# Moving the sample state update from the mLSTM stage into the steps of the first out-projection product

## The chip, the cores and the metric

The kernel runs on one core of one Trainium2 chip. A core has a matrix engine (PE, with its weight loads shown as PEld), a vector engine (DVE), a scalar engine (ACT), GpSimd (POOL), a sync engine (SP) that here only issues transfers, and 16 DMA engines that all queues share. The metric is device time in microseconds (us); lower is better.

## What is computed

One decoder layer on 256 prompt tokens and 8 sample sequences of 4 tokens. A combined input projection feeds an mLSTM branch and a dilated attention branch; both are projected, gated and summed, then come an output projection, a mixture of 32 experts, and a per-layer embedding. The part that matters here, cut from the reference, is the mLSTM state of the samples (8 sequences, 4 heads, a 256 x 256 matrix each) and the first lines of the finish:

```python
def step(carry, inp):            # mLSTM, one chunk
    C, n, m = carry
    ...
    num = einsum('bhjs,bhsd->bhjd', sc, vc) + a_int[..., None] * einsum('bhde,bhje->bhjd', C, qc)
    ...
    C_new = a_c[..., None, None] * C + einsum('bhs,bhsd,bhse->bhde', ws, vc, kc)
    ...
u = sigmoid(ga) * (hA @ w_pa) + sigmoid(gb) * (hB @ w_pb)
h = h + u @ w_o
h = h + moe(rmsnorm(h, norm2), ...)
```

So the old state C of a sample is used twice: the query product reads it (it ends in hA, which the first out-projection `hA @ w_pa` needs), and the update makes C_new, which is only an output.

## The kernel before

`layer` runs as a row of blocks. Inside a block each engine has its own hand-written order and waits on semaphores; between blocks all engines meet. The blocks in question are the mLSTM stage (L943 to L1230), the block of the products (L1313 to L1542) and the expert loop (L1563 to L1842).

**mLSTM stage.** Four heads of the prompt are done first (L992 to L1022), then the samples. The state of sample b is a tile of 1 MB (128 partitions, 4 heads, 2 halves of 256). Three tile buffers `ct[0..2]` are filled by SP at the stage's start (L949), and right behind them the whole first output weight `w_pa` (4 MB) goes to `wa`, a part of `za` (L951). The loop over b (L1042) then does, for each tile: on PE the query product (L1046, 8 matmuls that add into `psN_`), then four pairs of outer products `km` x `wv` into four PSUM banks (L1061); on DVE the masked keys `km` (L1201) and four updates `ct = decay * ct + bank` (L1207); on SP the store of the tile to `C_s` (L958); on ACT the load of tile b+3 into the buffer that the store has left (L1118). After the loop DVE finishes the sample's output (L1209 to L1220), PE turns `zm` and `zw` (L1074, L1079) and DVE writes them to `hAT` (L1225, L1229).

**Products.** `xs_products` (L1293) runs three times: `hAT` with `w_pa` in `wa` (32 matmul steps for the two prompt tiles at L1304, then 32 small ones for the samples at L1309), `hBT` with `w_pb`, and `uT` with `w_o`, which SP loads into `wa` once the first product is done (L1326). DVE first splits the expert biases b1 and b2 (L1457 to L1462), then multiplies each product by its gate (L1466); the second product waits for the first of these. SP, in this order: `w_pb`, router weights, biases, chunks 0 to 2 of expert 0 into `ring`, `w_o`, the embedding weights, chunks 3 to 5, and two chunks of expert 1 into `ahead`.

**Experts.** Each expert's weights are six chunks of 2 MB through the six buffers of `ring`; SP reloads a buffer when PE has counted it used.

Of the kernel before, what the change touches and what calls it, by code (L numbers as in the profile page):

```python
# [34 lines left out]
P = 128  # L35
D = 1024
# [160 lines left out]
def layer(nc, x_prompt, x_sample, cache_k0, cache_v0, cache_k1, cache_v1, cache_k2, cache_v2, w_in, w_pa, w_pb,  # L197
# [9 lines left out]
    def sem(stack, name):  # L207
        return stack.enter_context(nc.semaphore(name))
# [76 lines left out]
    s_wa = sem(front, "s_wa")  # L285
    mid = ExitStack()
# [260 lines left out]
    def CBc(name):  # L547
        o, n = CB_AT[name]
        return cb[:, o:o + n]
# [352 lines left out]
    ct = (ct2[:, 0], ct2[:, 1], xT[:, :, :].rearrange("p k n -> p (k n)")[:, 0:MH * 2 * MD].rearrange("p (h n) -> p h n", h=MH))  # L902
# [3 lines left out]
    wv = qkT_[:, 0, :]  # L906
    upbank = lambda j: (psTR, psSC)[j // 2][:, j % 2, :]
    km = sb(ap, "km", [P, 2, MD])
# [23 lines left out]
    s_ct = [sem(ap, f"s_ct{i}") for i in range(3)]  # L932
    s_cts = [sem(ap, f"s_cts{i}") for i in range(3)]
    s_cq, s_km, s_up, s_upd = (sem(ap, n) for n in ("s_cq", "s_km", "s_update", "s_updated"))
# [8 lines left out]
    with nc.Block() as block:  # L943
        @block.sync
        def _(sp):
            sp.dma_start(nrow[:, :], n_rows).then_inc(s_ld, 16)
            sp.dma_start(ntok[:, :], n_tok).then_inc(s_ld, 16)
            for b in range(3):
                sp.dma_start(ct[b], CT[:, :, b].rearrange("p h k v -> p h (k v)")).then_inc(s_ct[b], 16)  # L949
            sp.wait_ge(s_stored, n_stored[0])  # L950
            sp.dma_start(wa, w_pa[0].rearrange("(k p) n -> p k n", p=P)).then_inc(s_wa, 16)  # L951
            for hd in range(MH):
                sp.wait_ge(s_co, 2 * hd + 2)
                sp.dma_start(C_p[hd].rearrange("(a p) e -> p a e", p=P), cst[:, hd % 2].rearrange("p (a e) -> p a e", a=2)).then_inc(s_cst[hd % 2], 16)
# [8 lines left out]
            for i in range(3):  # L963
                sp.wait_ge(s_cts[i], 16 * len(range(i, NB, 3)))
            for i in range(2):
                sp.wait_ge(s_cst[i], 32 * MH // 2)
            sp.wait_ge(s_stored, n_stored[0])

        @block.tensor
        def _(pe):  # L970
# [71 lines left out]
            for b in range(NB):  # L1042
                pe.wait_ge(s_ct[b % 3], 16 * (b // 3 + 1))
                for half in range(2):
                    for j in range(MH):
                        last = pe.matmul(psN_[32 * j:32 * j + 32, 1, 0:MD], qmm[:, half, b, 32 * j:32 * j + 32],  # L1046
                                         ct[b % 3][:, j, half * MD:(half + 1) * MD],
                                         start=(b == 0 and half == 0), stop=(b == NB - 1 and half == 1))
                last.then_inc(s_cq, 1)
                pe.wait_ge(s_km, b + 1)  # L1050
                for j in range(MH):
                    if b:
                        pe.wait_ge(s_upd, MH * (b - 1) + j + 1)
                    elif j == 0:
                        pe.wait_ge(s_mte, MH + 1)
                        pe.wait_ge(s_mtse, MH)
                    elif j == 2:
                        pe.wait_ge(s_w_, MH + 1)
                        pe.wait_ge(s_co, 2 * MH)
                    for half in range(2):  # L1060
                        last = pe.matmul(upbank(j)[:, half * MD:(half + 1) * MD],  # L1061
                                         km[32 * j:32 * j + 32, b % 2, half * P:(half + 1) * P],
                                         wv[32 * j:32 * j + 32, :], start=True, stop=True)
                    last.then_inc(s_up, 1)

            pe.wait_ge(s_ha, 8)
            pe.wait_ge(s_upd, MH * NB)
# [14 lines left out]
        def _(act):  # L1082
# [43 lines left out]
        def _(dve):  # L1126
# [71 lines left out]
            for b in range(NB):  # L1198
                if b >= 2:
                    dve.wait_ge(s_up, MH * (b - 1))  # L1200
                dve.tensor_scalar(km[:, b % 2, :], zw[:, 1, :], CBc("brow")[:, b:b + 1], KS, ALU.mult, ALU.mult).then_inc(s_km, 1)  # L1201
                dve.wait_ge(s_cq, b + 1)
                for j in range(MH):
# [11 lines left out]
            finish(ntok[:, :], sm1[:, 3:4], SC_(1), zw[:, 3, :])  # L1215
            dve.wait_ge(s_sq, 9)
# [4 lines left out]
            dve.wait_ge(s_cts[2], 32)  # L1221
            for n in range(4):
                dve.wait_ge(s_hat, n + 1)
                t, half = n // 2, n % 2
                dve.tensor_tensor(hAT[:, 4 * half:4 * half + 4, t * P:(t + 1) * P], psTR[:, n % 2, :].rearrange("p (q n) -> p q n", q=4),  # L1225
                                  mnc[:, 4 * half:4 * half + 4].unsqueeze(2).to_broadcast([P, 4, P]), ALU.mult).then_inc(s_hae, 1)
# [47 lines left out]
    work = [selU[:, :, i * E:(i + 1) * E] for i in range(4)]  # L1274
    scratch = sb(ap, "scratch", [P, 3, P])
# [6 lines left out]
    pR = pb(ap, "pR", [P, 512])  # L1282
    s_wb, s_sm = sem(ap, "s_wb"), sem(ap, "s_smallw")
# [9 lines left out]
    def xs_products(pe, xt, kt, wts, first_wait, n0, pX, pX2, s_pa, s_pe_):  # L1293

        for t in range(3):
            if n0 + t >= 3:
                pe.wait_ge(s_pe_, n0 + t - 2)
            for s_ready, value, per_tile in first_wait:
                if t == 0 or per_tile:
                    pe.wait_ge(s_ready, value + per_tile * t)  # L1300
            if t < 2:
                for c in range(2):
                    for k in range(kt):
                        last = pe.matmul(pX[t][:, c, :], xt[:, k, t * P:(t + 1) * P], wts[k][:, c * 512:(c + 1) * 512],  # L1304
                                         start=(k == 0), stop=(k == kt - 1))
            else:
                for k in range(kt):
                    for g in range(4):
                        last = pe.matmul(pX2[32 * g:32 * g + 32, 0:D // 4], xt[:, k, SEQ:TOK], wts[k][:, g * 256:(g + 1) * 256],  # L1309
                                         start=(k == 0), stop=(k == kt - 1))  # L1310
            last.then_inc(s_pa, 1)

    with nc.Block() as block:  # L1313
        @block.sync
        def _(sp):
# [19 lines left out]
            sp.wait_ge(s_wa, 32)  # L1335
# [7 lines left out]
        def _(pe):  # L1343
            xs_products(pe, hAT, KT, wa_, [(s_wa, 16, 0)], 0, pX, pX2, s_pa, s_pe_)
# [14 lines left out]
            xs_products(pe, uT, KT, wa_, [(s_wa, 32, 0), (s_ute, 2, 2)], 6, pX, pX2, s_pa, s_pe_)  # L1359
# [90 lines left out]
        def _(dve):  # L1450
# [4 lines left out]
            gb = (zg[:, 0, D:2 * D], zg[:, 1, D:2 * D], zgw[:, 1, :])  # L1455
            dve.wait_ge(s_b1, 32)
# [407 lines left out]
    with nc.Block() as block:  # L1864
# [10 lines left out]
        def _(pe):  # L1875
# [28 lines left out]
            pe.wait_ge(s_wa, 48)  # L1904
# [121 lines left out]
```

## Time and profile before

| | us |
|---|---|
| median of 3 runs | 1669.16 (1666.66 to 1669.29) |
| the profiled execution | 1662.89 |
| its span, first to last instruction | 1661.1 |
| mLSTM stage, loop over the sample tiles | 494.6 to 547.9 |
| rest of the mLSTM stage | 547.9 to 557.1 |
| first product | 557.1 to 589.8 |
| first matmul of expert 0 | 673.3 |

Over the whole span PE is busy 90%, DVE 39%, ACT 13%, and the page's GB/s line stands at 428 to 429 from slice 18 to slice 37 of 40. The busy shares are averages over stages with different limits, so they are read stage by stage: the view of windows gives each engine's busy time, the granted clock of PE (1.00 is the upper level of 2.4 GHz, 0.50 the lower of 1.2 GHz) and the DMA share in a stretch; the timeline gives single instructions with the idle time before them and what ended it; the DMA view gives, per queue, bytes and the time that its packets took as a share of the 16 engines' time.

### The profile page before, as it was taken

Reading aid. Unit: us, or ns where it says so; the run is one execution under the profiler, and the core shown is the slowest. Engines: PE = TensorE matmul, PEld = TensorE weight load, DVE = VectorE, ACT = ScalarE, POOL = GpSimd, SP = SyncE. Lnnn points to the kernel's source line nnn. Section 1 sums busy time; section 2 is a strip of 40 time slices with the busy share of each in tenths; the row PEclk is TensorE's granted clock in tenths of the full one; section 3 lists DMA queues with packets and bytes.
Section 4 is the critical chain, followed back from the end, with each engine's and each line's share of the span. In section 5 each row is a group of like instructions: output and inputs, shape, how many; then the busy total and the mean of one; then the engine's idle time right before and its main releaser. Section 6 shows DMA issues by size and latency. Waiting matters only on the chain. (4 is left out here: it accounts for less than half of the span.)

```text
span 1661.1 us, 20137 instructions
## 1 busy us (share of the span) xinstructions
PE 1501.5 (90%) x8077; PEld 715.5 (43%) x8077; DVE 652.7 (39%) x1048; ACT 213.0 (13%) x387; POOL 0.3 (0%) x5
## 2 busy tenths in 40 slices
PE   6999999865684799899999999999999999999977
PEld 4777777551552345333333333333333333333333
DVE  5555565354154314233343333323333333333333
ACT  1101110221030001101011111101111110101112
POOL 0000000000000000000000000000000000000000
PEclk9999999987697798999999999999999999999978
DMA  4888889599647663689999999999999999999950
GB/s 166 303 308 311 318 322 357 222 311 429 246 164 278 270 267 127 267 338 429 429 428 428 428 428 428 428 428 429 428 428 428 429 428 428 428 428 428 428 236 29
DMA packets 65928, 574.61 MB, mean 346 GB/s; under 512 B 5940, under 2 KB 8344, under 8 KB 38104
## 3 DMA queue, kind: packets, MB, share of 16 engines
q1 hardware_dynamic: 60840, 565.66, 83.3%
q10 hardware_dynamic: 5040, 8.26, 1.4%
q8 instruction: 37, 0.61, 0.2%
q14 instruction: 11, 0.09, 0.0%
HBM read 560.23 MB, written 67.80 MB: 378 GB/s over the span
## 5 line engine op out<-in xcount | busy, mean ns | idle before, releaser
L1642 PE MATMUL eG<-ring,hBT 128*64 128x512 f32 x1008 | 262.6, 599 | 2.3 <-DMA ring<-w 2.2
L1642 PE MATMUL eL<-ring,hBT 128*64 128x512 f32 x1008 | 259.0, 592 | 0.0
L1684 PE MATMUL eY<-ring,hBT 128*64 128x512 f32 x1024 | 233.9, 598 | 22.0 <-ACT hBT L1724 22.0
L1793 DVE SCALAR_TENSOR_TENSOR h<-eS,rgg,h 128x512 f32<-128x512 f32 (+1 forms) x192 | 135.0, 743 | 209.2 <-PE eS L1668 205.4
L1766 DVE TENSOR_SCALAR xT<-eG 128x512 f32<-128x512 f32 x32 | 22.1, 692 | 302.1 <-PE eL L1642 302.1
L405 PE MATMUL psT<-whi,xhi 128*128 128x512 f32 x336 | 136.9, 407 | 1.2 <-ACT zg L473 1.2
L1642 PEld LDWEIGHTS eL<-ring,hBT 128*64 128x64 f32 x1008 | 72.4, 137 | 143.9 <-issue 143.9
L405 PE MATMUL psT<-whi,xlo 128*128 128x512 f32 x336 | 132.8, 395 | 0.0
L405 PE MATMUL psT<-wlo,xhi 128*128 128x512 f32 x336 | 132.1, 393 | 0.0
L1684 PEld LDWEIGHTS eY<-ring,hBT 128*64 128x64 f32 x1024 | 68.0, 136 | 144.5 <-issue 114.9
L1642 PEld LDWEIGHTS eG<-ring,hBT 128*64 128x64 f32 x1008 | 66.1, 136 | 129.7 <-issue 119.8
L344 DVE CAST whi<-wraw 128x2048 fp32r<-128x2048 f32 x42 | 51.5, 1227 | 122.4 <-PE psT L409 122.4
L345 DVE TENSOR_TENSOR wlo<-wraw,whi 128x2048 fp32r<-128x2048 f32 x42 | 96.3, 2293 | 1.4
L1618 PE MATMUL eA<-zg,selU 128*64 128x512 f32 x396 | 90.6, 592 | 1.7 <-DVE selU L1755 1.7
L1733 ACT ACTIVATE xT<-xT 128x512 f32<-128x512 f32 x32 | 20.2, 631 | 467.8 <-DVE xT L1766 467.8
L1668 PE MATMUL eS<-yS,selT 128*128 128x512 f32 x192 | 72.1, 457 | 3.4 <-DVE yS L1779 2.7
L405 PEld LDWEIGHTS psT<-whi,xhi 128*128 128x128 f32 x336 | 63.1, 188 | 27.3 <-issue 14.8
L405 PEld LDWEIGHTS psT<-whi,xlo 128*128 128x128 f32 x336 | 63.1, 188 | 14.9
L405 PEld LDWEIGHTS psT<-wlo,xhi 128*128 128x128 f32 x336 | 63.3, 188 | 13.2
L1668 PEld LDWEIGHTS eS<-yS,selT 128*128 128x128 f32 x192 | 29.3, 191 | 81.2 <-issue 75.4
L1304 PE MATMUL pX<-za,xT 128*128 128x512 f32 x128 | 56.8, 605 | 0.7 <-PEq L943 0.7
L1618 PEld LDWEIGHTS eA<-zg,selU 128*64 128x64 f32 x396 | 28.4, 137 | 58.1 <-issue 56.0
(407 smaller groups left out, 1274.4 us busy)
## 6 DMA issues: line engine op xcount, KB each, us to landing
ring<-w SPq DMA_DIRECT2D x190, 2048.0 KB, 18.5
wraw<-w_in SPq DMA_DIRECT2D x42, 1024.0 KB, 7.0
k_s<-cache_k SPq DMA_DIRECT2D x8, 2040.0 KB, 10.2
v_s<-cache_v SPq DMA_DIRECT2D x8, 2040.0 KB, 31.8
k_s<-cache_k SPq DMA_DIRECT2D x4, 2032.0 KB, 9.8
v_s<-cache_v SPq DMA_DIRECT2D x4, 2032.0 KB, 9.9
kv<-KT_cache SPq DMA_DIRECT2D x4, 1792.0 KB, 12.5
za<-KT_cache SPq DMA_DIRECT2D x4, 1792.0 KB, 14.6
```

Source lines behind the costliest of these rows:

```text
L344: return (lambda: dve.tensor_copy(high, raw), lambda: dve.tensor_tensor(low, raw, high.bitcast(F32), ALU.subtract))
L345: lambda: dve.tensor_tensor(low, raw, high.bitcast(F32), ALU.subtract))
L405: last = pe.matmul(ps[:, c, :], a[:, k0 + k, t * P:(t + 1) * P], b[:, k, c * 512:(c + 1) * 512], start=(k0 + k == 0 and a is xh and b is w ...
L1304: last = pe.matmul(pX[t][:, c, :], xt[:, k, t * P:(t + 1) * P], wts[k][:, c * 512:(c + 1) * 512], start=(k == 0), stop=(k == kt - 1))
L1618: last = pe.matmul(pA[64 * c:64 * c + 64, :], selU[:, t, 0:CAP], x2[:, t, c * 512:(c + 1) * 512], start=(t == 0), stop=(t == 2))
L1642: last = pe.matmul(ps[64 * hh:64 * hh + 64, :], xgT[:, k % 4, (k // 4) * CAP:(k // 4 + 1) * CAP], src[:, c, col:col + 512], start=False, s ...
L1668: pe.matmul(pSc[c][:, :], selT[:, t * P:(t + 1) * P], yS[:, c, :], start=True, stop=True).then_inc(S["sc"], 1)
L1684: last = pe.matmul(pY[64 * hh:64 * hh + 64, :], acT[:, k % 4, (k // 4) * CAP:(k // 4 + 1) * CAP], ring[:, c, col:col + 512], start=False, ...
L1733: act.activation(sg, glu, ACT.Sigmoid, scale=ALPHA).then_inc(S["sg"], 1)
L1766: dve.tensor_scalar(glu, pG[:, :], LIMIT, None, ALU.min).then_inc(S["glu"], 1)
L1793: dve.scalar_tensor_tensor(out=x, in0=pSc[c][0:R, :], scalar=rgg[0:R, t:t + 1], in1=x, op0=ALU.mult, op1=ALU.add).then_inc(S["acc"], 1)
```

## The change

The mLSTM stage keeps only the query product. SP loads tiles 0 to 5 at the start of the stage (0 and 1 into `ct2`, 2 to 5 into the `za` area that `wa` will use), tiles 6 and 7 when tiles 0 and 1 have been read, and then `w_pa` in four pieces of 1 MB, each once the tile in its place has been read. The keys, `wv`, the decays and the row mask are kept in the free end of `za`. DVE no longer updates there, and its writes of the prompt's `hAT` stand ahead of the last norm of the samples.

In the block of the products ACT loads all eight tiles a second time, into `ring` buffers 1 to 4. PE does the outer products of sample b after step 5 + 3b of the first product, into the banks `pT`, `pR` and `pX2`, and waits after step 31 until DVE has made all 32 updates, since `pX2` is needed next. DVE does keys and updates ahead of the bias splits. SP stores each updated tile ahead of `w_o`; then come `w_o`, chunk 0, and, when all stores have landed, chunks 1 and 2.

```diff
@@ mLSTM stage, SP
-            for b in range(3):
-                sp.dma_start(ct[b], CT[:, :, b].rearrange("p h k v -> p h (k v)")).then_inc(s_ct[b], 16)
             sp.wait_ge(s_stored, n_stored[0])
-            sp.dma_start(wa, w_pa[0].rearrange("(k p) n -> p k n", p=P)).then_inc(s_wa, 16)
+            for b in range(6):
+                if b >= 4:
+                    sp.wait_ge(s_ct[b % 4], 16)
+                sp.dma_start(ct[b], CT[:, :, b].rearrange("p h k v -> p h (k v)")).then_inc(s_ct[b % 4], 16)
...
-            for b in range(NB):
-                sp.wait_ge(s_upd, MH * (b + 1))
-                sp.dma_start(C_s[:, :, b].rearrange("p h k v -> p h (k v)"), ct[b % 3]).then_inc(s_cts[b % 3], 16)
+            for b in range(6, NB):
+                sp.wait_ge(s_cq, b - 5)
+                sp.wait_ge(s_ct[b % 4], 16)
+                sp.dma_start(ct[b], CT[:, :, b].rearrange("p h k v -> p h (k v)")).then_inc(s_ct[b % 4], 16)
+            for i in range(4):
+                sp.wait_ge(s_cq, 3 + i)
+                sp.dma_start(wa[:, 2 * i:2 * i + 2, :],
+                             w_pa[0].rearrange("(k p) n -> p k n", p=P)[:, 2 * i:2 * i + 2, :]).then_inc(s_wa, 16)
...
@@ mLSTM stage, ACT
-            for b in range(3, NB):
-                act.wait_ge(s_cts[b % 3], 16 * (b // 3))
-                act.dma_start(ct[b % 3], CT[:, :, b].rearrange("p h k v -> p h (k v)")).then_inc(s_ct[b % 3], 16)
@@ mLSTM stage, DVE
-            for b in range(NB):
-                if b >= 2:
-                    dve.wait_ge(s_up, MH * (b - 1))
-                dve.tensor_scalar(km[:, b % 2, :], zw[:, 1, :], CBc("brow")[:, b:b + 1], KS, ALU.mult, ALU.mult).then_inc(s_km, 1)
-                dve.wait_ge(s_cq, b + 1)
-                for j in range(MH):
-                    dve.wait_ge(s_up, MH * b + j + 1)
-                    x = ct[b % 3][:, j, :]
-                    n = j * NB + b
-                    dve.scalar_tensor_tensor(out=x, in0=x, scalar=AC[:, n:n + 1], in1=upbank(j), op0=ALU.mult, op1=ALU.add).then_inc(s_upd, 1)
+            dve.tensor_copy(kk, zw[:, 1, :])
+            dve.tensor_copy(decay_, AC)
+            dve.tensor_copy(rows_of, CBc("brow"))
...
+            dve.wait_ge(s_cq, NB)
@@ products, SP
-            for c in range(3):
-                load_chunk(sp, 0, c)
+            for b in range(NB):
+                sp.wait_ge(s_upd, MH * (b + 1))
+                sp.dma_start(C_s[:, :, b].rearrange("p h k v -> p h (k v)"), ctile[b]).then_inc(s_cts, 16)
             sp.wait_ge(s_pa, 3)
             sp.dma_start(wa, w_o[0].rearrange("(k p) n -> p k n", p=P)).then_inc(s_wa, 16)
+            load_chunk(sp, 0, 0)
+            sp.wait_ge(s_cts, 16 * NB)
+            for c in (1, 2):
+                load_chunk(sp, 0, c)
@@ products, PE
+            def beside(step):
+                if step >= 5 and (step - 5) % 3 == 0 and (step - 5) // 3 < NB:
+                    state_update((step - 5) // 3)
+                if step == 4 * KT - 1:
+                    pe.wait_ge(s_upd, MH * NB)
@@ products, ACT
+            for b in range(NB):
+                if b >= 4:
+                    act.wait_ge(s_ct[b % 4], 48)
+                act.dma_start(ctile[b], CT[:, :, b].rearrange("p h k v -> p h (k v)")).then_inc(s_ct[b % 4], 16)
@@ products, DVE
+            for b in range(NB):
+                if b >= 2:
+                    dve.wait_ge(s_up, MH * (b - 1))
+                dve.tensor_scalar(km[:, b % 2, :], kk, rows_of[:, b:b + 1], KS, ALU.mult, ALU.mult).then_inc(s_km, 1)
+                dve.wait_ge(s_ct[b % 4], 32 + 16 * (b // 4 + 1))
+                for j in range(MH):
+                    dve.wait_ge(s_up, MH * b + j + 1)
+                    x, n = ctile[b][:, j, :], j * NB + b
+                    dve.scalar_tensor_tensor(out=x, in0=x, scalar=decay_[:, n:n + 1], in1=upbank[j], op0=ALU.mult, op1=ALU.add).then_inc(s_upd, 1)
             dve.wait_ge(s_b1, 32)
```

`state_update(b)` is the old pair of loops at L1061: wait for `km`, then for each head wait until DVE has read the bank, and two matmuls.

How the rows stand, in three places. PE at the end of the mLSTM stage, before (`mN` is the sum of the query products, `mTR` and `mSC` are the banks of the outer products):

```order
L1037 MATMUL mN<-sv,wt 128x257
L1040 MATMUL mX<-wk,cb 32x256
L1046 MATMUL mN<-ct,qmm 32x256 x8
L1061 MATMUL mTR<-mqkT,km 128x256 x4
L1061 MATMUL mSC<-mqkT,km 128x256 x4
```

and after:

```order
L1042 MATMUL mN<-sv,wt 128x257
L1045 MATMUL mX<-wk,cb 32x256
L1051 MATMUL mN<-ct,qmm 32x256 x16
L1051 MATMUL mN<-za,qmm 32x256 x32
L1051 MATMUL mN<-ct,qmm 32x256 x16
L1063 MATMUL mTR<-ca,zm 128x128 x16
L1068 MATMUL mTR<-ca,zw 128x128 x2
```

The eight query products now follow each other with no outer products between them, and the turns of `zm` follow at once.

PE around the first product, before:

```order
L943 UNCONDITIONAL_BRANCH
L1342 UNCONDITIONAL_BRANCH
L1304 MATMUL pX<-za,xT 128x512 x32
L1309 MATMUL pX<-za,xT 32x256 x32
L1304 MATMUL pX<-wb,hBT 128x512 x3
```

and after:

```order
L944 UNCONDITIONAL_BRANCH
L1331 UNCONDITIONAL_BRANCH
L1286 MATMUL pX<-za,xT 128x512 x6
L1340 MATMUL pT_<-za,ring 128x256 x4
L1340 MATMUL pR<-za,ring 128x256 x2
L1340 MATMUL pX<-za,ring 128x256 x2
L1286 MATMUL pX<-za,xT 128x512 x3
```

The 32 steps are now cut by eight groups of 8 outer products, after 6 steps and then after every third; the sample part (small matmuls of 32x256) comes behind the last five steps.

SP in the block of the products, with its waits, before:

```order
L1317 DMA wb<-w_pb 128x3x1024
L1318 DMA ple<-w_pb 128x1024
L1319 DMA wr<-w_router 128x256
L1320 DMA scratch<-b_router 128x32
L1321 DMA ring<-b 128x1024
L1322 DMA ring<-b 128x512
L1265 DMA ring<-w 128x4096 x3
L1326 DMA za<-w_o 128x8x1024 [waits s_products]
L1328 DMA wb<-w_ple 128x2x1024 [waits s_products]
```

and after:

```order
L1305 DMA ring<-b 128x1024
L1306 DMA ring<-b 128x512
L1309 DMA C_s<-ring 512x1x512 [waits s_updated] x8
L1311 DMA za<-w_o 128x8x1024 [waits s_products]
L1244 DMA ring<-w 128x4096
L1244 DMA ring<-w 128x4096 [waits s_cstates]
L1244 DMA ring<-w 128x4096
L1317 DMA wb<-w_ple 128x2x1024 [waits s_products]
```

The eight stores, each with a wait on DVE, stand where the three chunk loads stood, and the chunk loads stand behind `w_o`.

## Rows read from the trace of the kernel before

**Rows 1.** Windows by stage: us, busy per engine (instructions), granted clock, DMA share, GB/s

```profile
494.60:547.90 53.30, 26.73 (x259) 13.35 (x258) 26.72 (x51) 0.05 (x1) 0.00 (x0) 0.69 0.67 237
...
557.10:589.80 32.70, 32.70 (x128) 14.67 (x128) 5.48 (x6) 0.00 (x0) 0.00 (x0) 0.95 0.71 286
...
673.30:1598.50 925.20, 900.16 (x4088) 321.24 (x4088) 321.50 (x533) 106.70 (x189) 0.00 (x0) 1.00 0.99 421
```

**Rows 2.** Timeline of PE, first matmul of an expert: start us, us, line, idle before

```profile
730.04 0.40 PE L1633 MATMUL eG<-b1hl,bsel 128*128 128x512 f32 x1
...
758.87 0.40 PE L1633 MATMUL eG<-b1hl,bsel 128*128 128x512 f32 x1
...
1540.36 0.40 PE L1633 MATMUL eG<-b1hl,bsel 128*128 128x512 f32 x1
...
1569.73 0.40 PE L1633 MATMUL eG<-b1hl,bsel 128*128 128x512 f32 x1
```

**Rows 3.** Waits of SP's queue, 300 to 1600 us: total us, times, longest us

```profile
SPq L1265 <- PE eL L1642: 426.2, 122, 11.5
```

**Rows 4.** Timeline of DVE, one tile of the loop

```profile
502.07 0.35 DVE L1201 TENSOR_SCALAR km<-zw,cb 128x256 f32<-128x256 f32 x1
503.71 1.41 DVE L1207 SCALAR_TENSOR_TENSOR ct<-ct,colsb,mTR 128x512 f32<-128x512 f32 x2 [1.29 <-PE mSC L1061]
...
506.35 0.35 DVE L1201 TENSOR_SCALAR km<-zw,cb 128x256 f32<-128x256 f32 x1
```

**Rows 5.** Timeline of PE, query products in the loop, 494 to 516 us

```profile
495.10 2.32 PE L1046 MATMUL mN<-ct,qmm 128*32 128x256 f32 x13
...
503.58 1.07 PE L1046 MATMUL mN<-xT,qmm 128*32 128x256 f32 x16
...
515.04 1.93 PE L1046 MATMUL mN<-ct,qmm 128*32 128x256 f32 x16 [7.12 <-DMA ct<-CT]
```

**Rows 6.** DMA queue of SP (q1), 447 to 475 us: packets, MB, share of 16 engines

```profile
q1 hardware_dynamic: 3364, 8.03, 78.3%
```

**Rows 7.** Issue to landing of the eight stores of tiles (the tile C_s)

```profile
DMA to landing us min/median/max: 4.3/5.9/8.5
```

**Rows 8.** Timeline of DVE, end of the mLSTM stage

```profile
548.91 0.48 DVE L1213 TENSOR_SCALAR ntok<-mN,colsb 128x256 f32<-128x256 f32 x1
...
556.48 0.29 DVE L1229 TENSOR_TENSOR xT<-mTR,cols 128x128 f32<-128x128 f32 x1 [0.37 <-PE mTR L1079]
```

**Rows 9.** Timeline of PE, first and third product

```profile
557.10 29.18 PE L1304 MATMUL pX<-za,xT 128*128 128x512 f32 x64 [0.66 <-PEq L943]
586.21 3.66 PE L1309 MATMUL pX<-za,xT 128*32 128x256 f32 x64
...
609.00 27.64 PE L1304 MATMUL pX<-za,xT 128*128 128x512 f32 x64
```

**Rows 10.** DMA queues (SP q1, ACT q10), 503 to 547 us, same columns

```profile
q1 hardware_dynamic: 3696, 7.34, 45.4%
q10 hardware_dynamic: 2640, 5.24, 35.1%
```

**Rows 11.** DMA queue of SP, 556 to 590 us, same columns

```profile
q1 hardware_dynamic: 1552, 9.32, 68.1%
```

**Rows 12.** Timeline of DVE, block of the products

```profile
568.94 0.69 DVE L1457 CAST b1hl<-ring 128x1024 fp32r<-128x1024 f32 x1 [12.17 <-DMA ring<-b]
...
572.59 1.23 DVE L1466 TENSOR_TENSOR zg<-pX,zg 128x1024 f32<-128x1024 f32 x1 [0.51 <-PE pX L1304]
```

**Rows 13.** Windows, columns as in rows 1: one or both queues moving tiles

```profile
508.00:510.00 2.00, 0.00 (x0) 0.00 (x0) 2.00 (x4) 0.00 (x0) 0.00 (x0) 0.72 1.05 410
510.00:512.00 2.00, 0.00 (x0) 0.00 (x0) 0.97 (x3) 0.00 (x0) 0.00 (x0) 0.50 1.04 282
...
535.00:540.00 5.00, 3.97 (x32) 1.88 (x32) 0.08 (x1) 0.00 (x0) 0.00 (x0) 0.54 0.95 333
```

**Rows 14.** Windows, columns as in rows 1: a DMA gap ahead of the experts

```profile
652.00:677.00 25.00, 21.00 (x89) 9.53 (x88) 10.74 (x47) 7.49 (x11) 0.00 (x0) 0.86 0.00 1
```

More of the change, by code:

```diff
@@ L285, in layer @@
     s_wa = sem(front, "s_wa")
+    upd = zaflat[:, KT * D:KT * D + 2 * MD + MH * NB + NB]
+    kk, wv = upd[:, 0:MD], upd[:, MD:2 * MD]
+    decay_, rows_of = upd[:, 2 * MD:2 * MD + MH * NB], upd[:, 2 * MD + MH * NB:]
+    s_ct = [sem(front, f"s_ct{i}") for i in range(4)]
+    s_km, s_up, s_upd, s_cts = (sem(front, n) for n in ("s_km", "s_update", "s_updated", "s_cstates"))
     mid = ExitStack()
@@ L901, in layer @@
     ct2 = sb(ap, "ct", [P, 2, MH, 2 * MD])
-    ct = (ct2[:, 0], ct2[:, 1], xT[:, :, :].rearrange("p k n -> p (k n)")[:, 0:MH * 2 * MD].rearrange("p (h n) -> p h n", h=MH))
+    ct = [(ct2[:, b % 6] if b % 6 < 2 else zaflat[:, (b - 2) * MH * 2 * MD:(b - 1) * MH * 2 * MD].rearrange("p (h n) -> p h n", h=MH))
+          for b in range(NB)]
     sv = sb(ap, "sv", [P, MD + 1])
@@ L931, in layer @@
     s_cst = [sem(ap, "s_cstored0"), sem(ap, "s_cstored1")]
-    s_ct = [sem(ap, f"s_ct{i}") for i in range(3)]
-    s_cts = [sem(ap, f"s_cts{i}") for i in range(3)]
-    s_cq, s_km, s_up, s_upd = (sem(ap, n) for n in ("s_cq", "s_km", "s_update", "s_updated"))
+    s_cq = sem(ap, "s_cq")
     s_sv, s_nn, s_nno, s_qmm = (sem(ap, n) for n in ("s_sv", "s_nnew", "s_nnew_out", "s_qmm"))
@@ L962, in _ @@
             store(sp, m_s, mnew[:, 1:1 + NB])
-            for i in range(3):
-                sp.wait_ge(s_cts[i], 16 * len(range(i, NB, 3)))
             for i in range(2):
@@ L1046, in _ @@
                         last = pe.matmul(psN_[32 * j:32 * j + 32, 1, 0:MD], qmm[:, half, b, 32 * j:32 * j + 32],
-                                         ct[b % 3][:, j, half * MD:(half + 1) * MD],
+                                         ct[b][:, j, half * MD:(half + 1) * MD],
                                          start=(b == 0 and half == 0), stop=(b == NB - 1 and half == 1))
                 last.then_inc(s_cq, 1)
-                pe.wait_ge(s_km, b + 1)
-                for j in range(MH):
[L1052 to L1064, printed above, removed]
             pe.wait_ge(s_ha, 8)
-            pe.wait_ge(s_upd, MH * NB)
             for n in range(4):
@@ L1215, in _ @@
             finish(ntok[:, :], sm1[:, 3:4], SC_(1), zw[:, 3, :])
+            for n in range(4):
+                dve.wait_ge(s_hat, n + 1)
+                t, half = n // 2, n % 2
+                dve.tensor_tensor(hAT[:, 4 * half:4 * half + 4, t * P:(t + 1) * P], psTR[:, n % 2, :].rearrange("p (q n) -> p q n", q=4),
+                                  mnc[:, 4 * half:4 * half + 4].unsqueeze(2).to_broadcast([P, 4, P]), ALU.mult).then_inc(s_hae, 1)
             dve.wait_ge(s_sq, 9)
@@ L1220, in _ @@
             dve.tensor_scalar(zw[:, 3, :], zw[:, 3, :], rsq[:, 8:9], None, ALU.mult).then_inc(s_ha, 1)
[L1221 to L1226, printed above, removed]
             for half in range(2):
@@ L1274, in layer @@
     work = [selU[:, :, i * E:(i + 1) * E] for i in range(4)]
+    km = ring[:, 5, 2048:2048 + 2 * MD].rearrange("p (a n) -> p a n", a=2)
+    ctile = [ring[:, 1 + b // 2, (b % 2) * MH * 2 * MD:(b % 2 + 1) * MH * 2 * MD].rearrange("p (h n) -> p h n", h=MH) for b in range(NB)]
     scratch = sb(ap, "scratch", [P, 3, P])
@@ L1291, in layer, with xs_products @@
     s_b1, s_b1x = sem(ap, "s_b1_loaded"), sem(ap, "s_b1_split")
-    def xs_products(pe, xt, kt, wts, first_wait, n0, pX, pX2, s_pa, s_pe_):
+    def xs_products(pe, xt, kt, wts, first_wait, n0, pX, pX2, s_pa, s_pe_, beside=None):
         for t in range(3):
@@ L1305, in xs_products @@
                                          start=(k == 0), stop=(k == kt - 1))
+                        if beside is not None:
+                            beside((2 * t + c) * kt + k)
             else:
@@ L1343, in _, with state_update @@
         def _(pe):
-            xs_products(pe, hAT, KT, wa_, [(s_wa, 16, 0)], 0, pX, pX2, s_pa, s_pe_)
+            def state_update(b):
+                pe.wait_ge(s_km, b + 1)
+                for j in range(MH):
+                    if b:
+                        pe.wait_ge(s_upd, MH * (b - 1) + j + 1)
+                    for half in range(2):
+                        last = pe.matmul(upbank[j][:, half * MD:(half + 1) * MD], km[32 * j:32 * j + 32, b % 2, half * P:(half + 1) * P],
+                                         wv[32 * j:32 * j + 32, :], start=True, stop=True)
+                    last.then_inc(s_up, 1)
+            def beside(step):
[3 more added lines that the diff above has]
+                    pe.wait_ge(s_upd, MH * NB)
+            xs_products(pe, hAT, KT, wa_, [(s_wa, 64, 0)], 0, pX, pX2, s_pa, s_pe_, beside)
             xs_products(pe, hBT, 4, wpb, [(s_wb, 32, 0)], 3, pX, pX2, s_pa, s_pe_)
@@ L1455, in _ @@
             gb = (zg[:, 0, D:2 * D], zg[:, 1, D:2 * D], zgw[:, 1, :])
+            for b in range(NB):
[3 more added lines that the diff above has]
+                dve.wait_ge(s_ct[b % 4], 32 + 16 * (b // 4 + 1))
+                for j in range(MH):
+                    dve.wait_ge(s_up, MH * b + j + 1)
+                    x, n = ctile[b][:, j, :], j * NB + b
+                    dve.scalar_tensor_tensor(out=x, in0=x, scalar=decay_[:, n:n + 1], in1=upbank[j], op0=ALU.mult, op1=ALU.add).then_inc(s_upd, 1)
             dve.wait_ge(s_b1, 32)
@@ L1903, in _ @@
             turn(1)
-            pe.wait_ge(s_wa, 48)
+            pe.wait_ge(s_wa, 96)
             product(0)
```

11 lines of the change are left out of this document (4 added, 7 removed).

## Prediction

> **What bounds the kernel now.** I read the windows by stage first. From 673.3 to 1598.5 us the experts run with the DMA share at 0.99 and PE busy for 900 of 925 us [rows 1]. The experts' period says which of the two holds: 28.83 us early (758.87 - 730.04), 29.37 us late (1569.73 - 1540.36) [rows 2]. So PE sets the pace until a lead of loaded chunks is used up, then the transfers do. The waits of SP's queue show that this stream is released by PE, which frees a buffer with each chunk it has used [rows 3]. Whatever starts the first expert earlier therefore moves PE and the stream alike, and the end with them, if expert 0's chunks are there in time. So the change has to be read ahead of 673.3.
>
> There the loop over the sample tiles takes 53.3 us, in which PE is busy for 26.7, DVE for 26.7 and DMA for 0.67 of the time [rows 1]: three parties in turn, none full. With loads at hand a tile takes 4.28 us (506.35 - 502.07): keys, outer products, four updates [rows 4]; later PE waits 7.12 us for a tile that must be stored before its buffer can be filled again [rows 5]. The first product that follows is PE alone: busy 32.70 of 32.70 us, with DMA at 0.71 [rows 1].
>
> All times below are on the profiled execution (1662.89 us, its span 1661.1). The median is 1669.16, 6.3 above it; I carry the saving over unchanged.
>
> **Part 1: the mLSTM stage without its updates.** Removed: 8 x 4.28 us of keys, outer products and updates, the wait for stores, and 8 MB of stores. What stays is the query products and the tail. The first pass ends at 497.4 (495.10 + 2.32), as before, since its tiles are loaded early; a pass takes 1.07 us at the upper clock, 1.93 at the lower [rows 5]. Tile 6 is issued at 497.4, tile 7 about 1.9 later, then `w_pa` behind passes 3 to 6, all on one queue: 2 x 1.05 + 4.19 = 6.29 MB. In the stage's opening SP's queue moved the same mixture at 0.783 x 28 / 8.03 = 2.73 us per MB [rows 6], so 17.2 us. A store lands 4.3 us after its issue at best [rows 7], of which 2.85 us are transfer (below): 1.45 us of start and finish. `w_pa` is there at 497.4 + 17.2 + 1.45 = 516.1, and the three small stores that SP waits for lie behind it on the same queue; 517 for the end of the stage. The engines are done sooner: tile 7 at about 504.7, its pass 505.8, then the tail of 7.9 us (548.91 to 556.77) [rows 8], 513.7. So the product starts at **517 instead of 557.1**, 40 earlier, and `w_pa`, so far hidden, becomes what is waited for. The four copies into `za` are under 0.4 us each beside PE's work.
>
> **Part 2: what the product takes on.** PE gets 8 groups of outer products, each at most the 1.29 us that DVE waits for one [rows 4]; DVE 8 x (0.35 + 2.8) us; ACT issues 8 loads, SP 8 stores. PE and DVE alone could go on at 4.28 us per tile, with three product steps of 0.86 (27.64 / 32 [rows 9]) under DVE's updates. The transfers are slower. From 503 to 547 us ACT's queue used 0.351 x 44 us for five tiles, **3.09 us** of all 16 engines per load; SP's used 0.454 x 44 us for 7 tiles, **2.85 us** per store [rows 10]. In the product both queues are full: SP has first 3.03 MB of `w_pb`, router and biases (at 0.681 x 34 / 9.32 = 2.48 us per MB 7.5 us [rows 11]), then one store per tile. If the two queues take turns, a load is done each 3.09 + 2.85 = **5.94 us**, longer than 4.28. The first tile lands 1.45 + 2 x 3.09 = 7.6 us after the start, the eighth 7 x 5.94 later, at 49.2; four updates of 0.7 [rows 4] end at **52 us** after the start. Both ends: were loads always first, the chain of PE and DVE would set the pace, 7.6 + 2.8 + 7 x 4.28 = 40 us; were SP's queue always first, 1.45 + 7.5 + 8 x 3.09 + 7 x 2.85 + 2.8 = 56 us. I take 52, since rows 10 come from the same two queues moving the same tiles, and they had no rank there.
>
> Queued behind that wait: on PE the sample part (3.66 us [rows 9]); on DVE the bias splits and the first gate product, 568.94 to 573.82, 4.9 us [rows 12], so far hidden under PE. The second product waits for the latter: 57 us after the start, at **574**. Before, it started at 557.10 + 32.7 = 589.8. Saved: **15.8 us**. Of the 40 us won, 24 go back into a product that waits for transfers.
>
> The rows show the two queues' limit directly: 410 GB/s with a store under way, 282 just after, when a load and the next store had been issued as well, at a DMA share of 1.04 [rows 13]. The Trainium skill, "DMA: Bandwidth & Descriptors", section "Issuing engines are not separate DMA queues", says that transfers started from SP and from ACT run on the same 16 engines and interleave, so that a second issuer saves issue time only; by it the sum is the one above. Were it not so, and the loads ran beside the stores for nothing, the time would be the 1642 of the second case below.
>
> **Part 3: what follows the product.** SP now holds chunks 0 to 2 (6.29 MB) until after `w_o`. From the sample part's end to expert 0 lie 83.5 us (589.8 to 673.3). In them the queue must move up to 3 MB of stores left over, `w_o`, six chunks, the embedding weights and two chunks ahead: 3 x 2.72 + 22.3 x 2.48 = 63.5 us. Before, DMA stood still for the last 25 us ahead of the experts [rows 14], so this is hidden, with 20 us to spare. `w_o` itself needs 4.19 x 2.48 + 1.45 = 12 of the 19 us between the second and the third product's start (609.00 [rows 9]), and little of the stores is left before it. I cost both at nothing.
>
> **The rivals.**
> *Forecast: transfers taking turns set the product's pace.* 1669.16 - 15.8 = 1653; with the start at 517 +- 2 and the last update between 48 and 56 us, 1648 to 1660. Chance 0.57.
> *PE and DVE set the pace,* since loads get ahead of stores or both are cheaper in long trains than in rows 10. Last update at 40, second product at 45 + 517 = 562: 28 us saved, 1642. For it: SP's stores can only follow the loads. Against: its first 3 MB do not. 0.18.
> *Reading and writing at once stays at the poor rate.* At 282 GB/s [rows 13] a tile needs 3.72 us each way, 7.44 per pair: last update at 9 + 52 + 2.8 = 64, second product at 586, 4 us saved, 1665. Against it: 333 GB/s over the five us of rows 13 with waits in them. 0.13, half of it within 0.2%.
> *Slower: PE at its lower clock.* In the loop the granted clock was 0.54 while PE worked in short bursts between waits for tiles [rows 13], and a pass took 1.93 instead of 1.07 [rows 5]. If the product, cut into pieces that wait, stays there, a step takes 1.73 and a group 2.6: 6 steps and a group 13.0, seven more tiles at 7.8 each 54.6, five steps 8.6, the sample part 7.3: 83.5 us, second product at 600.5, 10.7 us later than now, 1680. With that ending it decides from 6.3 us per tile on. Against it: with PE busy half of the time and gaps of 2 us the loop kept the upper clock up to 507 (a pass of 1.07 at 503.58 [rows 5]). The Trainium skill, "TensorE: Matmul & The Clock Gate", section "HAM oscillation — how this bites in real kernels", tells of this mechanism for loops whose matmuls are shorter than their wait for data; the trace agrees at 0.54, and the forecast does not follow it because here 3.9 us of work stand in each 5.94. 0.07.
> *No gain reaches the end,* because chunks come too late for expert 0 (over 20 us more transfer than in part 3): about 1669. 0.05.
>
> **How the numbers follow.** The likeliest case gives 1653. The range takes in the first three cases, 1641 to 1667, and leaves out the last two and the tails. 0.2% is 3.3 us, about what a measurement of this kernel can tell from no change. Faster by more: 0.57 + 0.18 + 0.07 = 0.82; within: 0.06 + 0.05 = 0.11; slower: 0.07.
>
> **What would show it.** In the changed kernel's profile: the first product's first matmul near 517 and a wait for the stage's last transfers before it; loads of tiles landing about 6 us apart on ACT's queue, DMA share near 1 through the product; DVE's updates waiting for DMA, not for PE; the second product near 574; then the same 83.5 us to expert 0 and the same 28.83 us period. Wrong would be: tiles 4.3 us apart (second case), a granted clock near 0.5 through the product (fourth), PE waiting for chunks in expert 0 (fifth), or a product that starts well after 517, if query products wait for tiles 6 and 7 longer than 6 us.

## The result, and the profile after

| | before | after |
|---|---|---|
| median, us | 1669.22 (1666.66 to 1671.88, 4 runs) | 1648.27 (1646.51 to 1651.58, 4 runs) |
| profiled execution (span) | 1662.89 (1661.1) | 1647.51 (1645.7) |
| first query product | 494.67 | 500.23 |
| first product starts | 557.10 | 523.99 |
| second product starts | 589.80 | 576.03 |
| first matmul of expert 0 | 673.3 | 658.30 |

After to before is 0.9877, 95% interval 0.9854 to 0.9899: 21 us saved, where 16 were forecast (1653, range 1641 to 1667). The two profiled executions lie only 15.4 us apart; why the medians say more is the business of experiments 5 and 10.

The windows by stage, with the columns of [rows 1]: the end of the mLSTM stage, the first product with its update, the experts.

```profile
500.20:524.00 23.80, 14.29 (x150) 8.09 (x149) 9.71 (x32) 0.71 (x3) 0.00 (x0) 0.72 0.73 266
524.00:576.00 52.00, 46.80 (x256) 21.55 (x256) 28.52 (x46) 0.00 (x0) 0.00 (x0) 0.90 1.00 381
...
659.30:1583.00 923.70, 898.38 (x4082) 320.52 (x4080) 321.53 (x533) 106.71 (x189) 0.00 (x0) 1.00 0.99 421
```

The loop of [rows 1] is gone. The product has grown from 32.7 to 52.0 us, and its DMA share from 0.71 to 1.00. The experts are as before. PE's timeline shows the stages' borders:

```profile
508.99 1.07 PE L1051 MATMUL mN<-ct,qmm 128*32 128x256 f32 x16 [1.21 <-DMA ct<-CT]
513.13 1.07 PE L1051 MATMUL mN<-ct,qmm 128*32 128x256 f32 x16 [3.07 <-DMA ct<-CT]
...
523.99 1.19 PE L1286 MATMUL pX<-za,xT 128*128 128x512 f32 x1 [2.57 <-PEq L944]
...
576.03 1.55 PE L1286 MATMUL pX<-wb,hBT 128*128 128x512 f32 x3
```

The second product starts with no wait. Inside the first, DVE's timeline has one row for the first two updates of each tile; here tiles 0 to 3 and 7, with the wait ahead of each:

```profile
535.59 1.41 DVE L1474 SCALAR_TENSOR_TENSOR ring<-ring,za,pT_ 128x512 f32<-128x512 f32 x2 [11.25 <-DMA ring<-CT]
...
540.81 1.41 DVE L1474 SCALAR_TENSOR_TENSOR ring<-ring,za,pT_ 128x512 f32<-128x512 f32 x2 [2.23 <-PE pX L1340]
...
546.71 1.41 DVE L1474 SCALAR_TENSOR_TENSOR ring<-ring,za,pT_ 128x512 f32<-128x512 f32 x2 [2.92 <-PE pX L1340]
...
550.98 1.41 DVE L1474 SCALAR_TENSOR_TENSOR ring<-ring,za,pT_ 128x512 f32<-128x512 f32 x2 [1.29 <-PE pX L1340]
...
568.59 1.41 DVE L1474 SCALAR_TENSOR_TENSOR ring<-ring,za,pT_ 128x512 f32<-128x512 f32 x2 [1.80 <-DMA ring<-CT]
```

The first tile comes 11.6 us after the product's start; the next two follow after 5.2 and 5.9 us; then the tiles are 4.27 us apart, which is the chain of [rows 4] with the same 1.29 us wait for PE; only the last waits for a transfer again. So the forecast's picture, a tile each 5.94 us by the transfers, is not what this row of waits shows. The windows over the late first tile say what PE does meanwhile:

```profile
531.99:535.99 4.00, 3.11 (x14) 1.06 (x6) 0.40 (x1) 0.00 (x0) 0.00 (x0) 1.00 1.02 370
535.99:539.99 4.00, 1.36 (x12) 1.26 (x16) 2.59 (x5) 0.00 (x0) 0.00 (x0) 0.75 1.04 399
539.99:543.99 4.00, 4.00 (x12) 1.54 (x7) 2.99 (x5) 0.00 (x0) 0.00 (x0) 0.50 1.05 393
```

PE stands behind the late tile and its updates (busy 1.36 of 4.00 us in the second window), its granted clock falls to 0.50, the lower level of 1.2 GHz, and the work after the wait runs there: these are the two long spacings.

### The profile page after: what moved, and what is told of

It reads as the page before. It is cut to its first block and busy times, and to the rows that moved or that the text cites. A ratio compares the mean times of both kernels' runs of the same rounds, so it can differ in the third digit from the quotient of the medians.

```text
span 1645.7 us, 20148 instructions
## 1 busy us (share of the span) xinstructions
PE 1500.4 (91%) x8077; PEld 713.3 (43%) x8077; DVE 652.7 (40%) x1051; ACT 212.9 (13%) x387; POOL 0.3 (0%) x5
## 5 line engine op out<-in xcount | busy, mean ns | idle before, releaser
L1785 DVE TENSOR_SCALAR xT<-eG 128x512 f32<-128x512 f32 x32 | 22.1, 692 | 302.6 <-PE eL L1661 302.6
L1286 PE MATMUL pX<-za,xT 128*128 128x512 f32 x128 | 61.4, 632 | 2.6 <-PEq L944 2.6
## 6 DMA issues: line engine op xcount, KB each, us to landing
ring<-w SPq DMA_DIRECT2D x190, 2048.0 KB, 19.3
```

Of the source, the lines that this page charges most:

```text
L1785: dve.tensor_scalar(glu, pG[:, :], LIMIT, None, ALU.min).then_inc(S["glu"], 1)
```

## The experiments

Theory A is the forecast's: loads and stores take turns, and their sum sets the product's pace. Theory B was read from the rows above: a late first tile, and behind it the chain of PE and DVE. Runs of one kernel scatter by 4 to 13 us, so small steps are judged by stage times in the traces. Two profiles of the changed kernel give 52.04 and 51.90 us for its product, so a difference of 1 us there is taken as one. The experiments ran on three chips; each ratio is to runs of before in the same set on the same chip.

| kernel | median, ratio to before (95%) | first query to first product, us | first to second product, us |
|---|---|---|---|
| before | 1669.22 | 62.43 | 32.70 |
| before, again (10) | 1668.32, 1.000 (0.9983 to 1.0017) | 64.54 | 33.32 |
| after | 1648.27, 0.9877 (0.9854 to 0.9899) | 23.76 | 52.04 |
| after, again (5) | 1649.88, 0.9881 (0.9861 to 0.9902) | 24.13 | 51.90 |
| 1 no update | 1628.62, 0.9766 (0.9741 to 0.9791) | 23.56 | 33.38 |
| 2 no stores | 1646.35, 0.9866 (0.9844 to 0.9889) | 24.41 | 51.90 |
| 3 tile 0 ahead of w_pb | 1646.22, 0.9870 (0.9848 to 0.9893) | 23.69 | 48.75 |
| 4 keys early | 1647.06, 0.9869 (0.9845 to 0.9893) | 23.49 | 52.53 |
| 6 keys early, no stores | 1645.08, 0.9857 (0.9835 to 0.9879) | 23.61 | 50.45 |
| 7 two tiles kept | 1641.68, 0.9834 (0.9811 to 0.9857) | 23.80 | 46.23 |
| 8 two tiles kept, keys early | 1640.94, 0.9818 (0.9793 to 0.9844) | 23.07 | 44.52 |
| 9 w_pa whole | 1646.94, 0.9880 (0.9854 to 0.9906) | 23.52 | 51.71 |

**1. What the update costs in the product.**

```diff
-            for b in range(NB):   # SP: stores; ACT: loads; DVE: keys and updates
-                ...
...
-            xs_products(pe, hAT, ..., s_pa, s_pe_, beside)
+            xs_products(pe, hAT, ..., s_pa, s_pe_)
```

> The changed kernel without the state update in the first product: no second load of the tiles, no outer products, no updates, and C_s is left unwritten. It is the first part of the change alone. Both theories: the product is bare PE work again, 32.7 us to the second product as before the change, against 52.0 us in the changed kernel's trace. So the second product and the end come 19 us earlier, about 1629 us. By the prediction's own sum the update costs 24 us in the product, which would give 1624 us. If less than 15 us come back (1633 us or more), then something behind the product (w_o, chunks of expert 0) takes it.

The product is bare again, 33.38 us. The update costs 18.5 to 18.7 us there, and the median shows it at the end: 1628.62, 0.9766 of before against 0.9877. So nothing behind the product takes the time back, and 24 in the forecast was 5 too many.

**2. Without the stores.**

```diff
-            for b in range(NB):
-                sp.wait_ge(s_upd, MH * (b + 1))
-                sp.dma_start(C_s[:, :, b]..., ctile[b]).then_inc(s_cts, 16)
...
-            sp.wait_ge(s_cts, 16 * NB)
```

> The changed kernel without the eight stores of the updated tiles (C_s is left unwritten); loads, outer products and updates stay. Theory A, loads and stores take turns on the DMA engines and set the product's pace, as predicted: without stores a load is done each 3.09 us, the chain of PE and DVE (4.28 us per tile) takes over, the last update ends near 40 us after the product's start instead of 47.3, and the kernel takes 1641 us. Theory B, the first tile comes late (11.6 us after the start, when nothing has been stored yet) and from then on PE and DVE set the pace: only the 1.8 us wait ahead of the last tile can go, 1646 to 1648 us.

51.90 us: nothing gained. The waits (engine, line, waited for: us in total, times, longest) and two windows of this kernel's product:

```profile
DVE ring L1470 <- DMA ring<-CT: 11.7, 1, 11.7
DVE ring L1470 <- PE pX L1336: 11.0, 7, 2.3
```

```profile
558.55:562.55 4.00, 3.67 (x23) 1.78 (x22) 2.71 (x5) 0.00 (x0) 0.00 (x0) 1.00 0.03 12
562.55:566.55 4.00, 3.67 (x22) 1.64 (x21) 2.71 (x6) 0.00 (x0) 0.00 (x0) 1.00 0.00 0
```

All loads are in long before the end, the DMA engines stand still, and the product takes as long. Theory A's cause, stores in the way of loads, can therefore not by itself be what makes it 52 us long. B's can: only the first tile is waited for, and the rest is the chain of PE and DVE.

**3. Tile 0 ahead of w_pb.**

```diff
+            sp.wait_ge(s_ct[0], 48)
             sp.dma_start(wb_[:, :, :], vpb[:, 0:3, :]).then_inc(s_wb, 16)
```

> The changed kernel, but SP waits for tile 0 of the second loading before it issues w_pb and the small weights (3 MB). Theory B, the first tile is late because 3 MB of SP's queue run beside it: it lands about 5 us after the product's start instead of 11.6, PE hardly stops and keeps its upper clock, the last update ends near 41 us instead of 47.3, and the kernel takes about 1641 us. Theory A, the sum of the transfers sets the end of the last update: the same bytes have to move, so the later tiles wait for DMA instead, and less than 2 us are gained (1646 to 1650 us).

Tile 0 lands 7.2 us after its issue, later than the 5 expected, but is no longer waited for: DVE's first update, at 529.71, waits for PE. After its first 4 us (0.52) PE's clock stays at 1.00, tiles 0 to 3 are 4.27 us apart, and 3.3 us are gained, not 7. DVE's timeline, tiles 0 and 3 to 5, shows where the rest went:

```profile
529.71 1.41 DVE L1475 SCALAR_TENSOR_TENSOR ring<-ring,za,pT_ 128x512 f32<-128x512 f32 x2 [8.11 <-PE pX L1341]
...
542.53 1.41 DVE L1475 SCALAR_TENSOR_TENSOR ring<-ring,za,pT_ 128x512 f32<-128x512 f32 x2 [1.29 <-PE pX L1341]
...
547.60 1.41 DVE L1475 SCALAR_TENSOR_TENSOR ring<-ring,za,pT_ 128x512 f32<-128x512 f32 x2 [2.09 <-DMA ring<-CT]
...
552.67 1.41 DVE L1475 SCALAR_TENSOR_TENSOR ring<-ring,za,pT_ 128x512 f32<-128x512 f32 x2 [2.08 <-DMA ring<-CT]
```

From tile 4 on each tile waits for its transfer, 5.07 to 5.10 us apart: A's mechanism, at 5.1 us a pair and not 5.94. So B names what was late first, and A what is late next. Its median (0.9870) doesn't resolve the 3 us.

**4. Keys early.**

```diff
+            keys(0)
+            keys(1)
             for b in range(NB):
                 ...  # four updates
+                if b + 2 < NB:
+                    keys(b + 2)
```

> The changed kernel, but DVE makes the keys of tile b+2 right behind the updates of tile b, so PE can begin a tile's outer products while DVE still updates the tile ahead. Theory B, chain of PE and DVE after a late first tile: the spacing of tiles falls from 4.28 us to PE's own 3.9 us (three steps of 0.86 and a group of 1.29) or to what the transfers allow, and the second product comes 1 to 3 us earlier, 1645 to 1647 us. Theory A, transfers set the pace: the spacing stays, no change, 1648 us.

No gain: 52.53 us. The chain did become shorter (two tiles are 3.87 and 3.97 us apart), but DVE's waits change sides. In the changed kernel most of them are for PE, and of the two for tiles one is the late first tile (11.3 us); with the keys early five are for tiles:

```profile
DVE ring L1474 <- DMA ring<-CT: 13.0, 2, 11.3
DVE ring L1474 <- PE pX L1340: 10.3, 6, 2.9
```

```profile
DVE ring L1478 <- DMA ring<-CT: 18.8, 5, 10.8
...
DVE ring L1478 <- PE pX L1340: 4.5, 2, 3.5
```

**5. The changed kernel again.**

> The changed kernel as it is, once more, to have its time and its stage times beside the next kernels on one chip. In the first set the stretch from the first transposes of the mLSTM stage to the first query product took 46.4 to 46.8 us in two profiles and 49.5 us in three, by the granted clock. Theory clock: this stretch falls on one of these two values here too, and the saving between two profiles moves with it by 3 us. In either case the product takes 52 us to the second product and the median is 1646 to 1650 us.

The clock theory holds for the stretch. From the stage's first transposes to the first query product, in which PE runs the same matmuls before and after the change, it took 46.44 to 46.78 us in seven of the twelve profiles of this study and 49.47 to 49.56 in five. The first window of 20 us of it in after, and then here:

```profile
450.71:470.71 20.00, 18.69 (x72) 14.34 (x72) 5.65 (x20) 2.73 (x6) 0.00 (x0) 0.61 0.93 330
```

```profile
452.23:472.23 20.00, 18.70 (x88) 14.64 (x88) 7.60 (x25) 3.52 (x8) 0.00 (x0) 0.77 0.93 324
```

PE is equally busy, but at a mean clock of 0.61 it gets through 72 instructions instead of 88. In all twelve profiles the length goes with the clock: it is back at 1.00 between 9 and 10 us after those transposes in the seven, between 15 and 16 us after in the five. Before's profile had the short stretch, after's the long one: 2.7 us that the change needn't make, since the changed kernel shows both. Whether it makes the long one more frequent is open: before had the short one in both of its profiles, the kernels with the change the long one in five of ten. The other half of the expectation fails: the two profiles of the changed kernel differ by 1.4 us, not 3, because the stage begins 1.5 us later here (452.23 against 450.71).

**6. Keys early and no stores together** (the edits of 4 and 2).

> The changed kernel with the keys made early and without the stores of C_s (left unwritten): the two edits that changed nothing when each was made alone. Theory D, two limits of the same length lie beside each other, the chain of PE and DVE behind a late first tile and the transfers: with both relaxed the tiles follow at 3.9 us, the last update ends near 44 us after the product's start instead of 47.3, and the second product comes 3 us earlier (about 49 us after the first). Theory B alone, only the late first tile and the low clock behind it count: no gain again, 52 us.

50.45 us. Each edit alone gained nothing, both together 1.5 us. So two limits do lie side by side (theory D), as the waits of experiments 2 and 4 say too; but the gain is half of what was expected: the late first tile and the slow tiles behind it (4.69 and 5.97 us apart) are still there, and from then on PE is busy without a gap.

**7. Tiles 6 and 7 kept and updated first, six loads instead of eight.**

```diff
-    ct2 = sb(ap, "ct", [P, 2, MH, 2 * MD])
+    ct2 = sb(front, "ct", [P, 2, MH, 2 * MD], side="right")   # later ring buffer 4
...
+    ORDER = (6, 7, 0, 1, 2, 3, 4, 5)
...
-            for b in range(NB):   # ACT
+            for b in range(NB - 2):
...
```

> The changed kernel, but the buffers of tiles 6 and 7 outlive the mLSTM stage (as ring buffer 4), these two tiles are updated first and not loaded again, so six loads instead of eight. Theories B and D: no wait for a first tile, PE keeps its upper clock, the chain of 4.28 us per tile runs from step 5 on, the last update ends near 39 us and the second product comes about 45 us after the first, 7 us earlier: 1640 us. Theory A (loads and stores take turns at 5.94 us per pair): six pairs, 7.5 + 6 x 5.94 + 2.8 = 46 us for the last update, second product 51 us after the first, no gain that can be measured.

46.23 us, 5.8 gained, as B and D expect (45) and A doesn't (51). By the time alone A isn't out: at the 5.1 us per pair of experiment 3 its sum would give 7.5 + 6 x 5.1 + 2.8 + 4.9 = 46 as well. The waits decide. No update waits for a transfer any more, all eight wait for PE, and from the first update on the tiles are 4.20 to 4.28 us apart to the end:

```profile
DVE ct L1485 <- PE pX L1350: 9.3, 2, 8.1
...
DVE ring L1485 <- PE pX L1350: 7.7, 6, 1.3
```

**8. The same with keys early and the three small stores ahead of w_pa.**

> As the kernel with the two kept tiles, and the keys of tile b+2 made behind the updates of tile b, and the three small stores n_s, m_p, m_s issued ahead of w_pa. Theory D: PE becomes the limit of the product (32 steps of 0.86, eight groups of 1.29 and the sample part of 3.7: 41.5 us, with its slow first steps 42 to 43), 2 us less than with the kept tiles alone; the small stores no longer lie behind w_pa, which ends the mLSTM stage up to 2 us earlier: 1636 to 1638 us. If the transfers set the pace all the same, the second product stays at 45 us or more after the first.

44.52 us and 23.07 us, the shortest of both that keep the update; the small stores bring 0.7 to 1.1 us of the 2 allowed for them. PE is now the limit: it is busy for all 4.00 us of every window of 4 us through the product, as in this one:

```profile
547.67:551.67 4.00, 4.00 (x33) 1.95 (x29) 2.99 (x5) 0.00 (x0) 0.00 (x0) 1.00 1.05 408
```

The median is 1640.94, 0.9818 of before (0.9793 to 0.9844), 9 us under the changed kernel on the same chip (1649.88); this version is faster than both kernels. The median lies 3 to 5 us over what was expected: its profile has the long stretch of experiment 5 again (49.56 us), and the product is 1.5 us over the expectation, at a clock of 0.50 in its first 4 us.

**9. w_pa in one transfer.**

```diff
-            for i in range(4):
-                sp.wait_ge(s_cq, 3 + i)
-                sp.dma_start(wa[:, 2 * i:2 * i + 2, :], ...).then_inc(s_wa, 16)
+            sp.wait_ge(s_cq, 6)
+            sp.dma_start(wa, w_pa[0]...).then_inc(s_wa, 64)
```

> The changed kernel with w_pa loaded by one transfer of 4 MB, issued when the query pass of tile 5 is done, in place of four pieces behind the passes of tiles 2 to 5. The sum of the prediction says that SP's queue is the limit (6.3 MB behind the first pass): tiles 6 and 7 (2.1 MB, 5.7 us) are still under way when pass 5 ends 7.6 us after the first query product, so the queue runs dry for 2 us at most, and the first product starts 24 to 26 us after the first query product instead of 23.8; the time is 1648 to 1651 us. If the pieces matter by more than that, w_pa's landing is late by several us and the product with it: 27 us or more, 1652 us.

23.52 us against 23.76 and 24.13: the four pieces bring nothing that these rows show, and the queue doesn't even lose the 2 us that I allowed. A reason would be that tiles 6 and 7, ahead of the pieces on the same queue, are waited for anyway; that is argued, not tried.

**10. The kernel before again.**

> The kernel before once more, for the stretch that the change touches. In its first profile the first query product and the second out-projection product lay 95.1 us apart, in the two profiles of the changed kernel 75.8 and 76.0. If this stretch is what the change alters and the rest of the difference between profiles is the granted clock and the loads ahead of it, it takes 95 us again (within 0.5), and the stretch from the stage's first transposes to the first query product takes 46.5 or 49.5 us. If the first profile of before was an odd one in this stretch, it takes 96.5 us or more.

64.54 + 33.32 = 97.86 us between the first query product and the second out-projection product, against 95.13. So this stretch moves by 2.7 us between two profiles of one kernel, and the one that the sum was made on was the shorter, mostly in the loop: in it PE waited 15.6 us for tiles, here:

```profile
PE mN L1046 <- DMA ct<-CT: 19.1, 4, 9.1
```

In the changed kernel the stretch takes 75.80 and 76.03. The change therefore saves 19.1 to 22.1 us there, which holds the medians' 21.

## Where the prediction was right and where it was wrong

**What bounds the kernel.** Right. An expert still takes 28.83 us early (772.71 - 743.88) and 29.36 late, and expert 0 starts 15.0 us earlier where the second product starts 13.8 earlier.

```profile
743.88 0.40 PE L1652 MATMUL eG<-b1hl,bsel 128*128 128x512 f32 x1
772.71 0.40 PE L1652 MATMUL eG<-b1hl,bsel 128*128 128x512 f32 x1
...
1525.83 0.39 PE L1652 MATMUL eG<-b1hl,bsel 128*128 128x512 f32 x1
1555.19 0.40 PE L1652 MATMUL eG<-b1hl,bsel 128*128 128x512 f32 x1
```

**Part 1, the stage's end.** The mechanism was right: the engines were done at 521.8, and SP waited for its last small store, behind `w_pa`, until 523.4 (510.2 + 13.2).

```profile
SPq L972 <- DMA m_s<-mnew: 13.2, 1, 13.2
```

The time, 517 against 523.99, was off by 7.0. 2.8 of it is that the whole stage began later (first transposes at 450.71, before 447.89), 2.7 the clock of experiment 5. Neither is shown to belong to the change: experiment 9, which has it too, begins the stage at 448.15 and has the short stretch; but the other profiles with the change begin it at 450.2 to 453.8, so this isn't settled. The term itself, 22.3 us from the first query product to the first product, measured 23.8. The price of 2.73 us per MB held, 0.721 x 24 / 6.32 = 2.74 from 500 to 524 us (columns as in [rows 6]):

```profile
q1 hardware_dynamic: 2208, 6.32, 72.1%
```

Too small was what I had added for start and finish: from the issue of tile 6 (503.06) to the product's start lie 20.9 us, where the sum had 19.6 (497.4 to 517). Tiles 6 and 7 landed 7.3 us after their issue (median), so pass 7 ran at 513.13, 12.9 us after the first, where the sum had 10; the engines still ended ahead of the queue.

**Part 2, the product.** The place of the loss was right, and so was the direction (of 38.7 us won in the stage, 62.43 to 23.76, 19.3 are given back; I had said 24 of 40). The price, 57 us to the second product, measured 52.0, and the working behind it was wrong at three terms:

- *The first tile, 7.6 us after the start, measured 11.6.* I let the two queues take turns from the first tile on. In fact the 0.82 MB of the first 4 us (524 to 528) were all SP's, and when tile 0 landed, at 535.6, SP's queue had moved 2.5 of its 3 MB and ACT's 1.2. This is near the order of my upper bound, SP's queue first: 1.45 + 7.5 + 3.09 = 12.0; but not the same, since SP's biases landed only at 537.7 and 539.2. Experiment 3 shows the cause: hold the 3 MB back and the tile lands 7.2 us after its issue, and the wait is gone.
- *The pair of load and store, 5.94 us, measured 5.1 where it decides* (experiment 3). By shares it is 2.58 us per MB for loads (0.463 x 25 / 4.48) and as much for stores (0.583 x 25 / 5.64), 2.71 a tile and 5.42 a pair; the two shares sum to 1.05, and 5.42 / 1.05 is 5.2. Rows 10 came from a loop in which each transfer waited for another; in an unbroken stream the same tiles are cheaper. Why they are was not tried.

```profile
q1 hardware_dynamic: 2837, 5.64, 58.3%
q10 hardware_dynamic: 2267, 4.48, 46.3%
```

(These are the two queues from 545 to 570 us of after, columns as in [rows 6].) Both shares sum to 1.05, the engines' full time, at 403 to 416 GB/s but for a few slices; in experiment 3 ACT's queue alone has 1.03 of it (525 to 529 us). So one queue alone can fill the engines, and two share them. The Trainium skill, "DMA: Bandwidth & Descriptors", section "Issuing engines are not separate DMA queues", says that transfers run on the same 16 engines whichever engine started them; the trace agrees.

- *What sets the pace.* With 5.1 instead of 5.94, transfers and the chain of PE and DVE (4.27) end together: tile 7 is updated at 568.59, where the chain alone would have come to 563.81 + 4.27 = 568.08. Experiments 2 and 4 take a part of one each and gain nothing, 6 takes both and gains. So the forecast's case and the first rival both describe half of it. The rival's 45 us for the product failed at the late first tile; without that (experiment 7) it is 46.2.

The 4.9 us behind the last update were nearly right, 4.7 (571.3 to 576.03), but not for the reason given: the first gate product was done at 575.6, and PE, busy without a gap from 568 us on, came to the second product 0.4 us later.

The slower rival, PE at its lower clock, did appear, for some 6 us behind the late tile: 2.6 us (5.2 + 5.9 - 2 x 4.27) and not some 30. The poor rate of 282 GB/s did not appear in this stream.

**Part 3.** Right but for 1.2 us. From the second product to expert 0 lie 82.3 us (before 83.5), with the DMA engines idle ahead of the experts again; PE waits 2.6 us for chunks in the expert loop, before 2.2 (the page's first group).

```profile
640.00:663.00 23.00, 19.75 (x87) 8.80 (x86) 8.74 (x42) 5.88 (x7) 0.00 (x0) 0.92 0.00 0
```

**The sum.** Stage + 1.5, product - 5.0: in the touched stretch 19.3 us were saved on the profiles, 3.5 more than forecast. Behind the second product the profile of after is another 1.6 us shorter, 1.2 of it up to expert 0, which I had at nothing and which no experiment explains; ahead of the stretch it is 5.6 us longer (2.82 + 2.74, part 1). That the two profiled executions lie 15.4 us apart, next to the 15.8 of the sum, is therefore luck. The medians lie 21 us apart (15.4 + 6.3 - 0.8): before's profiled execution, on which the sum was made, was 6.3 us under its median, after's only 0.8, and in the touched stretch before's was 2.7 us shorter than the profile of experiment 10.

## What to carry to other kernels

When work with its transfers is moved into a stage that had room, the first transfer is priced with what the other queues move at the same time (here 11.6 us, and 7.2 with the other queue held back), not by its own size alone; order the small urgent one first, or keep what is already in memory and start with that. Two limits of nearly equal length hide each other: an edit that gains nothing alone is no proof that its limit isn't there, so relax both once. And if a sum is made on one profiled execution, see in a second profile how far the stretch in question moves by itself.

## What the runs showed of the hardware that I had not expected

Two queues that read and write different tiles at once moved 403 to 416 GB/s in most of 25 us, where the loop of before with the same tiles and queues had 282 to 333 in places [rows 13]. So mixing reads and writes is not by itself what made the loop poor. Nor were the engines idle in the row with 282: its DMA share is 1.04. And a lower rate at a full share doesn't need two queues: in experiment 3 ACT's queue alone, at a share of 1.03, moved 370 GB/s from 525.24 to 529.24. What makes the same bytes dearer there was not tried.

The stretch that all kernels share, from the mLSTM stage's first transposes to the first query product, fell on two lengths 2.7 to 3.1 us apart, by when PE's granted clock came back to 1.00 after the block ahead. The changed kernel shows both with the same instructions (49.52 us and, in experiment 5, 46.51), so it moves from one profile to the next without any edit; what decides it was not tried.
